# Stick-breaking attention of the prompt: softplus sums moved from TensorE matmuls to a VectorE scan along the keys

## The chip, the cores and the metric

The kernel runs on one core of a Trainium2 chip. The metric is the device time of one execution in microseconds (us). TensorE does the matmuls into PSUM, VectorE and ScalarE read PSUM and SBUF, GpSimd works on SBUF, and SyncE issues the transfers. Each engine works through a queue of its own in order and waits on semaphores.

## The reference, cut to what matters

Two request groups go through two layers. Layer 1 is a stick-breaking attention over 16 heads of 64 columns; the prompt group has 512 positions. For each query, the weight of a key is a sigmoid of its logit, times the chance that no later key (nearer to the query) has taken the stick:

```python
z = jnp.einsum('bqhd,bkhd->bhqk', qi, k32) * scale + bias32
mask = (k_pos[None, :] < pi[:, None])[None, None]
log_1mb = jnp.where(mask, jax.nn.log_sigmoid(-z), 0.0)
after = lax.cumsum(log_1mb, axis=3, reverse=True) - log_1mb
w = jnp.where(mask, jnp.exp(jax.nn.log_sigmoid(z) + after), 0.0)
return jnp.einsum('bhqk,bkhd->bqhd', w, v32)
```

With softplus(z) = max(z, 0) + ln(1 + exp(-|z|)), the weight is exp(z minus the sum of softplus over this key and all later ones that the query sees). The output times silu(gate) goes through a projection.

## The kernel before

All matmuls of the two layers use weights in panels of 128 columns. A panel is loaded by SyncE into a ring of four slots, scaled by GpSimd (L684), split into a high and a low part by ScalarE (`w_hi`, L838) and VectorE (`w_lo`, L1590), and TensorE multiplies it in 48 matmuls of 272 columns (L1147).

Prompt attention goes over 8 pairs of heads. A step for pair i has four rounds, j = 0 to 3 (`QB` is 4). In round j the dense panel j of pair i (keys, values, queries, gate) is multiplied in two halves, and around it stands the attention of pair i - 1. TensorE's queue in round j: first half of the panel; logits of round j + 1 (`logits`, L1348, with the triangle mask at L1351); second half; values of round j - 1 (`values`, L1381); in rounds 1 and 2 the turn of keys or values into rows (`turn_prompt`, L1327); then the softplus sums of round j (`after`, L1365 and L1368). In round 3 the logits between the halves are those of round 0 of the next pair.

Logits stand in one of two PSUM slots (`z_ring`, by j % 2), keys on partitions and queries along the columns. Round j takes key block 3 - j, counted from the end, and all queries that may see it, (j + 1) x 128 columns. ScalarE makes the absolute value, Exp and Ln (`logs`, L998, L1003, L1007); VectorE makes max(z, 0) (`relu_z`, L1857), adds both and splits the sum in a high and a low part for TensorE (`softplus`, L1868 to L1871). The sum over later keys runs over partitions, so it is made by matmuls with a triangle and with a full matrix of -1, added onto the logits in the same PSUM slot. ScalarE takes the exponential from there (`weights`, L1014), and the result, keys on partitions, goes straight into the values matmul.

VectorE's queue in round j: `relu_z` of round j + 1, copying the dense panel out (`evacuate`, L1912 to L1926), `softplus` of round j + 1, the low part of a later weight panel (L1590), and in round 0 the gated output (`out_gated`, `o_s`, L1879), in round 1 its low part (`out_low`, `act_lo`, L1886) and the turned keys (`k_nat`, L1893), in round 2 the turned values (`vb_nat`, L1893). ScalarE's queue in round j: `logs` of round j + 1, the high part of a weight panel (L838), `weights` of round j, in round 0 the high part of the gated output (`out_hi`, `act_hi`, L1045), and behind round 3 the silu of the gate (L1034) with two loads of its function tables.

The dense panel has one accumulator, `acc[0]`; the next panel starts when VectorE has copied the last one out. The first step has no attention, the second no output to gate, and the last (pair 7) has no dense panel. Behind it come the sample group's attention, which reads 33.5 MB of pages, and the two projections.

Of the kernel before, what the change touches and what calls it, by code (L numbers as in the profile page):

```python
# [72 lines left out]
def build(nc, x_prompt, x_sample, cache_k, cache_v, page_table, p_prompt, p_sample, g_norm, w_in_a, ln_v_g,  # L73
# [54 lines left out]
    with ExitStack() as ctx:  # L128
# [26 lines left out]
        negtri_r = place("negtri_r", [P, P], F32R)  # L155
        negones_r = place("negones_r", [P, P], F32R)
# [99 lines left out]
        soft_hi = place("soft_hi", [P, 2, (QB * (QB + 1) // 2 + 1) * P], F32R, at)  # L256
        soft_lo = place("soft_lo", [P, 2, (QB * (QB + 1) // 2 + 1) * P], F32R, at)
        absz = [place(f"absz{n}", [P, 2, (QB - 1 + n) * P], F32, at) for n in range(2)]
        relz = [place(f"relz{n}", [P, 2, (QB - 1 + n) * P], F32, at) for n in range(2)]
        wts = place("wts", [P, 2, TP], F32, at)  # L260
        o_s = place("o_s", [P, TP], F32, at)
# [48 lines left out]
        zb = [ctx.enter_context(nc.psum_tensor(f"zb{n}", [P, 512], F32)) for n in range(2)]  # L310
# [3 lines left out]
        z_ring = [zb, [acc[1][:, 0, :], acc[1][:, 1, :]]]  # L314
# [80 lines left out]
        soft_done = sem("soft_done")  # L395
        soft_split = sem("soft_split")
        after_done = sem("after_done")
# [34 lines left out]
        N_CONST = 19  # L432
# [21 lines left out]

        def soft_at(j, par):

            return (j * (j + 1) // 2 if j > 0 else par * (QB * (QB + 1) // 2)) * P
# [164 lines left out]
        def _(pool):  # L622
# [31 lines left out]
                               pattern=[[-1, P]], channel_multiplier=1).then_inc(const_set, 1)  # L654
# [7 lines left out]
            pool.tensor_copy(negtri_r[:, :], negtri[:, :]).then_inc(const_set, 1)  # L662
            pool.tensor_copy(negones_r[:, :], negones[:, :]).then_inc(const_set, 1)
# [161 lines left out]
        def _(act):  # L825
# [163 lines left out]
            blk, wblk, opair, ah = Count(), Count(), Count(), Count()  # L989

            def logs(j, a):

                w = (j + 1) * P
                z = [absz[j % 2][:, e, 0:w] for e in range(2)]
                for e in range(2):
                    blk.step()
                    wait_apart(act, z_full, blk.now())
                    nc.scalar.activation(z[e], z_ring[j % 2][e][:, 0:w], ACT.Abs, bias=bias_of(a, e))\  # L998
                        .then_inc(act_step, 1)
                    ah.step()  # L1000
                for e in range(2):
                    act.wait_ge(act_step, ah.now(e - 1))
                    nc.scalar.activation(z[e], z[e], ACT.Exp, scale=-1.0).then_inc(act_step, 1)  # L1003
                ah.step(2)
                for e in range(2):
                    act.wait_ge(act_step, ah.now(e - 1))
                    nc.scalar.activation(z[e], z[e], ACT.Ln, bias=1.0).then_inc(log_done, 1)  # L1007

            def weights(j, a):
                w = (j + 1) * P  # L1010
                for e in range(2):
                    wblk.step()
                    wait_apart(act, after_done, wblk.now())
                    nc.scalar.activation(wts[:, e, 0:w], z_ring[j % 2][e][:, 0:w], ACT.Exp, bias=bias_of(a, e))\  # L1014
                        .then_inc(exp_done, 1)

            def pair_step(i, par, dense, att, prev):

                for j in range(QB):
                    if att and j < QB - 1:  # L1020
                        logs(j + 1, i - 1)
# [4 lines left out]
                    if att:  # L1026
                        weights(j, i - 1)
# [10 lines left out]
                else:  # L1038
                    accs.step(2)
# [10 lines left out]
            with repeat(act, NP // 2 - 1, (panel, 8), (blk, 4 * QB), (wblk, 4 * QB), (ah, 8 * QB), (accs, 8),  # L1050
                        (opair, 2)) as m:
# [76 lines left out]
        def _(pe):  # L1128
            panel, accs, blk = Count(), Count(), Count()
# [256 lines left out]
            def pair_step(par, dense, att, prev, first=False):  # L1386

                for j in range(QB):
# [24 lines left out]
                    if att:  # L1413
                        after(j, 1 - par)
# [692 lines left out]
```

## Time and profile before

| | us |
|---|---|
| three runs | 1105.69, 1109.45, 1112.38 |
| their median | 1109.45 |
| the profiled execution (its span) | 1108.5 |
| TensorE busy in that span | 1057.6 |
| VectorE busy | 588.1 |
| ScalarE busy | 419.4 |
| GpSimd busy | 227.5 |
| five steady pairs of the prompt attention (624 to 816) | 192 |

The span is the profiled execution's own time, from its first to its last instruction; nothing else of that execution is measured. Busy times are counted over the whole span, so they say little about one stage: TensorE, for instance, is busy all the time in the dense stages and less in the last pair of the attention.

### The profile page before, as it was taken

What the parts mean: (1) busy time and instruction counts of PE and PEld (TensorE: products, weight loads), DVE (VectorE), ACT (ScalarE), POOL (GpSimd) and SP (SyncE); (2) the same over time, 40 slices, a digit from 0 to 9 for tenths busy, and PEclk for the clock granted to TensorE, in tenths of its full rate; (3) what the DMA queues carried; (4) which work ended last, traced back from release to release, by engine and by line L of the source; (5) the groups of instructions that cost most, each with busy time, mean ns of one, the idle gap of its engine ahead of it and who ended that gap; (6) DMA issues with size and microseconds to landing.
All of it is one profiled execution on the core that took longest, in us unless ns stands there. A gap on an engine that the chain in (4) does not pass through costs nothing.

```text
span 1108.5 us, 20424 instructions
## 1 busy us (share of the span) xinstructions
PE 1057.6 (95%) x7928; PEld 966.7 (87%) x7928; DVE 588.1 (53%) x883; ACT 419.4 (38%) x686; POOL 227.5 (21%) x198
## 2 busy tenths in 40 slices
PE   6999989999999999999899999999987999899996
PEld 6889989999999999999888888888865766689996
DVE  6544464443334446655676786677665233246634
ACT  5111154442133332432345546555553222222421
POOL 2000042220022223335422212210001000013231
PEclk8999989999999999999999999999997899879998
DMA  9322212223222242222122122212107788603202
GB/s 256 93 77 76 76 39 80 80 86 106 76 76 76 76 135 76 76 77 76 58 76 77 58 77 76 76 57 76 38 20 277 271 288 312 212 20 93 62 1 81
DMA packets 148268, 111.29 MB, mean 100 GB/s; under 512 B 3970, under 2 KB 138258, under 8 KB 148114
## 3 DMA queue, kind: packets, MB, share of 16 engines
q1 hardware_dynamic: 148210, 110.49, 32.5%
q8 instruction: 39, 0.64, 0.2%
q14 instruction: 19, 0.16, 0.0%
HBM read 103.53 MB, written 6.95 MB: 100 GB/s over the span
## 4 chain that ended last, share of the span: by engine, by line
PE 89%; DVE 5%; ACT 2%; issue 1%; DMA 1%; SPq 0%; POOL 0%; DVEq 0%; ACTq 0%; POOLq 0%
PE acc L1147 64%; PE acc L1443 2%; PE ob_pair L1303 2%; PE ob_pair L1381 2%; PE zb L1501 2%; PE zb L1272 1%; PE acc L1365 1%; PE ob_pair L1457 1%; PE acc L1348 1%; PE acc L1368 1%; PE zb L1492 1%; PE ob_pair L1327 1%; PE zb L1348 1%; PE zb L1466 1%; DVE vt L1698 1%
## 5 line engine op out<-in xcount | busy, mean ns | idle before, releaser
L1147 PE MATMUL acc<-act_hi,w_hi 128*128 128x272 f32 x1904 | 402.3, 293 | 8.5 <-DVE act_lo L1619 4.2
L1147 PE MATMUL acc<-act_hi,w_lo 128*128 128x272 f32 x1904 | 394.9, 289 | 0.0
L1147 PE MATMUL acc<-act_lo,w_hi 128*128 128x272 f32 x1904 | 394.7, 289 | 0.0
L1147 PEld LDWEIGHTS acc<-act_hi,w_hi 128*128 128x128 f32 x1904 | 300.7, 189 | 13.4 <-issue 8.8
L1147 PEld LDWEIGHTS acc<-act_lo,w_hi 128*128 128x128 f32 x1904 | 300.9, 190 | 0.0
L1147 PEld LDWEIGHTS acc<-act_hi,w_lo 128*128 128x128 f32 x1904 | 299.3, 190 | 0.0
L838 ACT ACTIVATE w_hi<-raw 128x1024 fp32r<-128x1024 f32 x120 | 125.5, 1051 | 149.6 <-PE acc L1147 143.7
L1590 DVE TENSOR_TENSOR w_lo<-raw,w_hi 128x1024 fp32r<-128x1024 f32 x120 | 154.2, 1286 | 16.0 <-ACT w_hi L838 14.7
L684 POOL TENSOR_TENSOR raw<-raw,cols 128x1024 f32<-128x1024 f32 x32 | 65.6, 2053 | 173.2 <-DMA raw<-in_w_kv_dram 89.8
L746 POOL TENSOR_TENSOR u_r<-u_r,s_t 128x544 f32<-128x544 f32 x16 | 36.2, 2265 | 134.7 <-DVE s_t L1793 134.7
L932 ACT ACTIVATE g_r<-g_r 128x544 f32<-128x544 f32 x16 | 10.5, 659 | 109.5 <-DVE g_r L1799 109.5
L1799 DVE TENSOR_TENSOR g_r<-acc,rinv 128x544 f32<-128x544 f32 x16 | 11.6, 724 | 56.7 <-PE acc L1147 56.7
L1868 DVE TENSOR_TENSOR soft_hi<-relz,absz 128x128 fp32r<-128x128 f32 (+3 forms) x64 | 41.0, 641 | 1.1 <-ACT absz L1007 1.1
L1443 PEld LDWEIGHTS acc<-ident,kpage 128*128 128x128 f32 x256 | 33.7, 162 | 8.4 <-issue 5.2
L1626 DVE TENSOR_TENSOR h<-acc,h 128x544 f32 x24 | 17.4, 724 | 44.6 <-PE acc L1147 41.6
L715 POOL TENSOR_TENSOR sq_a<-h 128x544 f32<-128x544 f32 x21 | 23.0, 1094 | 87.3 <-DVE h L1842 61.6
L1698 DVE TENSOR_TENSOR vt<-acc,rinv 128x544 f32<-128x544 f32 x16 | 11.6, 724 | 53.4 <-PE acc L1147 53.4
L1619 DVE SCALAR_TENSOR_TENSOR act_lo<-h,cols,act_hi (+1 forms) x24 | 29.0, 1229 | 19.3 <-ACT act_hi L852 19.3
L1616 DVE TENSOR_TENSOR act_lo<-s_t,act_hi 128x544 f32 (+1 forms) x16 | 11.6, 726 | 51.0 <-ACT act_hi L936 51.0
L970 ACT ACTIVATE gate<-gate 128x544 f32<-128x544 f32 x16 | 10.6, 660 | 73.8 <-DVE gate L1833 73.8
L852 ACT ACTIVATE act_hi<-h,cols x16 | 12.0, 751 | 69.1 <-DVE h L1626 69.1
L1443 PE MATMUL acc<-ident,kpage 128*128 128x128 f32 x256 | 36.7, 305 | 1.1 <-DMA kpage<-in_cache_k_dram 0.8
(260 smaller groups left out, 1343.4 us busy)
## 6 DMA issues: line engine op xcount, KB each, us to landing
raw<-in_w_in_a_dram SPq DMA_DIRECT2D x48, 512.0 KB, 4.0
kpage<-in_cache_k_dram SPq DMA_DIRECT2D x32, 512.0 KB, 5.8
vpage<-in_cache_v_dram SPq DMA_DIRECT2D x32, 512.0 KB, 5.1
raw<-in_w_out_a_dram SPq DMA_DIRECT2D x16, 512.0 KB, 3.9
raw<-in_w_ple_gate_dram SPq DMA_DIRECT2D x16, 512.0 KB, 3.8
raw<-in_w_kv_dram SPq DMA_DIRECT2D x16, 512.0 KB, 3.8
raw<-in_w_in_b_dram SPq DMA_DIRECT2D x16, 512.0 KB, 3.9
raw<-in_w_out_b_dram SPq DMA_DIRECT2D x8, 512.0 KB, 5.6
```

What stands on the lines that cost most here:

```text
L684: pool.tensor_tensor(raw[:, s, :, :], raw[:, s, :, :], gain[:, :, None].to_broadcast([P, KT, P]), ALU.mult).then_inc(raw_scaled, 1)
L715: pool.tensor_tensor(sq_scratch[0][:, :], hn, hn, ALU.mult).then_inc(sq_step, 1)
L746: pool.tensor_tensor(u_r[:, :], u_r[:, :], s_t[:, :], ALU.mult).then_inc(us_done, 1)
L838: nc.scalar.activation(w_hi[:, s, :, :], raw[:, s, :, :], ACT.Copy).then_inc(hi_made, 1)
L1147: mm = pe.matmul(t[:, c, 0:TH], wt[:, s, kt, :], xt[:, kt, c * TH:(c + 1) * TH], start=start and kt == kts[0] and wt is w_hi and xt is xh, ...
L1303: mm = pe.matmul(t[:, c, 0:TH], wt[:, kt, cs], xt[:, kt, c * TH:(c + 1) * TH], start=kt == 0 and wt is wp_hi and xt is p_hi, stop=kt == PK ...
L1348: pe.matmul(z_ring[j % 2][e][:, 0:w], kt_t[r, par, kb * P:(kb + 1) * P], qt_t[r, par, kb * P:TP], start=True, stop=False, skip_group_check ...
L1443: mm = pe.transpose(t[:, m, g * P:(g + 1) * P], kpage[b % 2][:, g, (2 * two + m) * P:(2 * two + m + 1) * P], ident[:, :])
L1590: dve.tensor_tensor(w_lo[:, s, :, :], raw[:, s, :, :], w_hi[:, s, :, :].bitcast(F32), ALU.subtract)\
L1619: dve.scalar_tensor_tensor(one(act_lo[into]), one(h), gain[:, sl(n)], one(act_hi[into]).bitcast(F32), ALU.mult, ALU.subtract).then_inc(x_l ...
L1698: dve.tensor_tensor(halves(vt[:, k % 2, :]), both(t), halves(rinv[:, :]), ALU.mult)\
L1868: dve.tensor_tensor(soft_hi[:, e, a:a + w], r, z, ALU.add).then_inc(soft_done, 1)
```

## The change

Queries stand on partitions now and keys along the columns. Round j takes query block j and the keys up to it, (j + 1) x 128 columns, so each round stands alone. VectorE adds up softplus along the columns from the last key to the first with one scan instruction a head, whose two adds take max(z, 0) and the logarithm; then it subtracts the running sum from the logits in PSUM, over both heads at once, into `relz`. ScalarE takes the exponential into `wts`. The weights now have queries on partitions, so TensorE turns them by transposes, 128 x 128 each, into the PSUM slot of the logits. ScalarE copies the first head's turned weights into `wts_t` and VectorE the second head's, and `values` multiplies them block by block. Logits wait for both copies instead of the exponential.

```diff
@@ ScalarE @@
             def weights(j, a):
                 w = (j + 1) * P
+                wrd.step()
+                wait_apart(act, left_done, wrd.now())
                 for e in range(2):
-                    wblk.step()
-                    wait_apart(act, after_done, wblk.now())
-                    nc.scalar.activation(wts[:, e, 0:w], z_ring[j % 2][e][:, 0:w], ACT.Exp, bias=bias_of(a, e))\
+                    nc.scalar.activation(wts[:, e, 0:w], relz[j % 2][:, e, 0:w], ACT.Exp, bias=bias_of(a, e))\
                         .then_inc(exp_done, 1)
 
+            def turned_weights(j):
+                w = (j + 1) * P
+                erd.step()
+                wait_apart(act, w_turned, erd.now())
+                nc.scalar.activation(wts_t[j % 2][:, 0, 0:w], z_ring[j % 2][:, 0, 0:w], ACT.Copy).then_inc(wt_act, 1)
+
             def pair_step(i, par, dense, att, prev):
                 for j in range(QB):
+                    if att and j > 0:
+                        turned_weights(j - 1)
+                    if prev and j == 0:
+                        turned_weights(QB - 1)
+                    if att:
+                        weights(j, i - 1)
                     if att and j < QB - 1:
                         logs(j + 1, i - 1)
...
-                    if att:
-                        weights(j, i - 1)
                     if j == 0 and prev:
                         opair.step()
                         out_hi(i - 2)
@@ TensorE @@
             def logits(j, par):
-                kb = QB - 1 - j
                 w = (j + 1) * P
-                for e in range(2):
-                    if not (blk.reg is None and blk.now() < 4):
-                        pe.wait_ge(exp_done, blk.now(-3))
-                    blk.step()
+                if not (rnd.reg is None and rnd.now() < 2):
+                    pe.wait_ge(wt_act, rnd.now(-1))
+                    pe.wait_ge(wt_dve, rnd.now(-1))
+                rnd.step()
...
+            def turn_weights(j):
+                trd.step()
+                pe.wait_ge(exp_done, trd.now() * 2)
                 for e in range(2):
-                    wblk.step()
-                    pe.wait_ge(soft_split, wblk.now())
-                    z = z_ring[j % 2][e]
-                    for soft in (soft_hi, soft_lo):
-                        for later in range(j):
-                            lw = (later + 1) * P
-                            at0 = soft_at(later, par)
-                            pe.matmul(z[:, w - lw:w], negones_r[:, :], soft[:, e, at0:at0 + lw], start=False,
-                                      stop=False, skip_group_check=True)
-                        at0 = soft_at(j, par)
-                        mm = pe.matmul(z[:, 0:w], negtri_r[:, :], soft[:, e, at0:at0 + w],
-                                       start=False, stop=soft is soft_lo, skip_group_check=True)
-                    mm.then_inc(after_done, 1)
+                    for kb in range(j + 1):
+                        mm = pe.transpose(z_ring[j % 2][:, e, kb * P:(kb + 1) * P], wts[:, e, kb * P:(kb + 1) * P],
+                                          ident[:, :])
+                mm.then_inc(w_turned, 1)
...
+                for kb in range(j + 1):
+                    for e in range(2):
+                        r = slice(e * DH, (e + 1) * DH)
+                        mm = pe.matmul(o_bank[r, j * P:(j + 1) * P], vb_nat[:, par, kb, r],
+                                       wts_t[j % 2][:, e, kb * P:(kb + 1) * P], start=kb == 0, stop=kb == j,
+                                       skip_group_check=True)
@@ VectorE @@
+            def suffix_sums(j):
                 w = (j + 1) * P
-                a = soft_at(j, par)
+                srd.step()
+                dve.wait_ge(rel_done, srd.now() * 2)
+                dve.wait_ge(log_done, srd.now())
                 for e in range(2):
...
-                    dve.tensor_tensor(soft_hi[:, e, a:a + w], r, z, ALU.add).then_inc(soft_done, 1)
-                    dve.tensor_tensor(r, r, z, ALU.add).then_inc(soft_done, 1)
-                    dve.wait_ge(soft_done, blk.now() * 2)
-                    dve.tensor_tensor(soft_lo[:, e, a:a + w], r, soft_hi[:, e, a:a + w].bitcast(F32), ALU.subtract)\
-                        .then_inc(soft_split, 1)
+                    r, z = relz[j % 2][:, e, 0:w][:, ::-1], absz[j % 2][:, e, 0:w][:, ::-1]
+                    dve.tensor_tensor_scan(z, r, z, 0.0, ALU.add, ALU.add).then_inc(scanned, 1)
+                dve.wait_ge(scanned, srd.now() * 2)
+                dve.tensor_tensor(relz[j % 2][:, :, 0:w], z_ring[j % 2][:, :, 0:w], absz[j % 2][:, :, 0:w],
+                                  ALU.subtract).then_inc(left_done, 1)
+
+            def turned_weights(j):
+                w = (j + 1) * P
+                erd.step()
+                dve.wait_ge(w_turned, erd.now())
+                dve.tensor_copy(wts_t[j % 2][:, 1, 0:w], z_ring[j % 2][:, 1, 0:w]).then_inc(wt_dve, 1)
 
             def pair_step(i, par, dense, att, prev, stored, first=False):
                 for j in range(QB):
+                    if att and j > 0:
+                        turned_weights(j - 1)
+                    if prev and j == 0:
+                        turned_weights(QB - 1)
                     if att and j < QB - 1:
                         relu_z(j + 1, i - 1)
```

The rest follows: `logs` makes Exp and Ln over both heads in one instruction, the triangle mask is turned, the splits `soft_hi` and `soft_lo` and two constant matrices are gone, and each engine's last step copies one more round.

TensorE, end of round 1 in the loop over pairs, before: the turned keys, the sums of round 1, then the next panel.

```order
L1327 MATMUL ob_pair<-ident,kt_t 128x128 [waits turn_read]
L1327 MATMUL ob_pair<-ident,kt_t 128x128 x3
L1359 REGISTER_ALU
L1365 MATMUL acc<-soft_hi,negones_r 128x128 [waits soft_split]
L1368 MATMUL acc<-soft_hi,negtri_r 128x256
L1365 MATMUL acc<-soft_lo,negones_r 128x128
L1368 MATMUL acc<-soft_lo,negtri_r 128x256
L1359 REGISTER_ALU
L1365 MATMUL acc<-soft_hi,negones_r 128x128 [waits soft_split]
L1368 MATMUL acc<-soft_hi,negtri_r 128x256
L1365 MATMUL acc<-soft_lo,negones_r 128x128
L1368 MATMUL acc<-soft_lo,negtri_r 128x256
```

The same place in the change; behind the transposes of the weights the next panel begins, and the last row is the logits of round 3 inside that panel (the first half of the panel, eleven rows, is left out ahead of it).

```order
L1330 MATMUL ob_pair<-ident,kt_t 128x128 [waits turn_read]
L1330 MATMUL ob_pair<-ident,kt_t 128x128 x3
L1359 ISA
L1362 MATMUL acc<-ident,wts 128x128 [waits exp_done]
L1362 MATMUL acc<-ident,wts 128x128 x3
L1387 REGISTER_ALU
L1319 REGISTER_ALU [waits lo_made]
L1150 MATMUL acc<-act_hi_77,w_hi 128x272 [waits acc_read]
...
L1351 MATMUL acc<-kt_t,qt_t 128x512 [waits wt_dve,wt_act]
L1351 MATMUL acc<-kt_t,qt_t 128x512
L1354 MATMUL acc<-unseen,ident_b 128x128 x2
```

The matmuls of the sums, which waited for VectorE's split, became four transposes that wait for ScalarE, and the logits now wait for two engines.

VectorE, from the sums of round 2 to the start of round 2's own queue, before.

```order
L1871 TENSOR_TENSOR soft_lo<-relz_119,soft_hi 128x384 [waits soft_done]
L1590 TENSOR_TENSOR w_lo<-raw,w_hi 128x1024 [waits hi_made]
L1883 REGISTER_ALU
L1886 ISA [waits o_hi,o_read]
L1886 TENSOR_TENSOR act_lo_78<-o_s,act_hi_77 128x512
L1950 ISA
L1892 ISA [waits kv_out0]
L1893 COPY k_nat<-ob_pair 128x512 [waits turned]
L1856 REGISTER_ALU
L1857 TENSOR_SCALAR relz_120<-acc,bias 128x512 [waits act_step]
```

The same stretch in the change; the scan is listed as SCALAR_TENSOR_TENSOR `absz`<-`relz`,`absz`.

```order
L1865 SCALAR_TENSOR_TENSOR absz_113<-relz_115,absz_113 128x384 [waits log_done,rel_done]
L1865 SCALAR_TENSOR_TENSOR absz_113<-relz_115,absz_113 128x384
L1867 TENSOR_TENSOR relz_115<-zb_pair,absz_113 128x768 [waits scanned]
L1587 TENSOR_TENSOR w_lo<-raw,w_hi 128x1024 [waits hi_made]
L1885 REGISTER_ALU
L1888 ISA [waits o_hi,o_read]
L1888 TENSOR_TENSOR act_lo_76<-o_s,act_hi_75 128x512
L1956 ISA
L1894 ISA [waits kv_out0]
L1895 COPY k_nat<-ob_pair 128x512 [waits turned]
L1874 COPY wts_t_119<-acc 128x256 [waits w_turned]
L1854 TENSOR_SCALAR relz_116<-acc,bias 128x512 [waits act_step]
```

The copy of round 1's turned weights stands behind the scans, the weight split, `act_lo` and `k_nat`, ahead of the next `relz`.

ScalarE, from the weight split of round 0 to the absolute values of round 2, before.

```order
L838 ACTIVATE w_hi<-raw 128x1024 [waits panel_done]
L324 REGISTER_ALU
L1014 ACTIVATE wts<-zb,bias 128x128 [waits after_done,const_set]
L324 REGISTER_ALU
L1014 ACTIVATE wts<-zb,bias 128x128 [waits after_done,const_set]
L324 REGISTER_ALU
L1045 ISA [waits o_read,const_set]
L1045 ACTIVATE act_hi_77<-o_s 128x512
L324 REGISTER_ALU
L998 ACTIVATE absz_117<-zb,bias 128x384 [waits z_full,const_set]
```

And in the change.

```order
L832 ACTIVATE w_hi<-raw 128x1024 [waits panel_done]
L322 REGISTER_ALU
L1048 ISA [waits o_read,const_set]
L1048 ACTIVATE act_hi_75<-o_s 128x512
L1013 ACTIVATE wts_t_118<-zb_pair 128x128 [waits w_turned,const_set]
L1006 ACTIVATE wts<-relz_116,bias 128x256 [waits left_done,const_set]
L1006 ACTIVATE wts<-relz_116,bias 128x256
L322 ISA
L992 ACTIVATE absz_113<-zb_pair,bias 128x384 [waits z_full,const_set] x2
```

The copy of round 0's turned weights stands behind `act_hi`, which waits for VectorE's `o_s`.

## Rows read from the trace of the kernel before

**Rows 1.** Busy time by stretch, from steady pair to last: start:end, length, then each engine's busy time (instructions), clock

```profile
core 0: us, PE busy (x) PEld busy (x) DVE busy (x) ACT busy (x) POOL busy (x), PEclk, DMA share, GB/s
624.00:816.00 192.00, 192.00 (x1414) 165.94 (x1415) 132.78 (x243) 106.51 (x205) 31.43 (x15) 1.00 0.22 65
```

**Rows 2.** Timeline of TensorE over one pair: start, length, instruction, count

```profile
627.36 0.41 PE L1147 MATMUL acc<-act_hi,w_hi 128*128 128x272 f32 x2
...
634.35 1.08 PE L1381 MATMUL ob_pair<-wts,vb_nat 128*64 128x512 f32 x4
635.36 0.33 PE L1368 MATMUL zb<-soft_hi,negtri_r 128*128 128x128 f32 x1
...
635.86 0.47 PE L1147 MATMUL acc<-act_hi,w_hi 128*128 128x272 f32 x2
...
639.02 0.92 PE L1348 MATMUL zb<-qt_t,kt_t 64*128 64x384 f32 x4
...
643.14 0.44 PE L1381 MATMUL ob_pair<-wts,vb_nat 128*64 128x128 f32 x4
643.51 0.66 PE L1327 MATMUL ob_pair<-ident,kt_t 128*128 128x128 f32 x4
643.92 0.31 PE L1365 MATMUL acc<-soft_hi,negones_r 128*128 128x128 f32 x1
...
644.92 0.41 PE L1147 MATMUL acc<-act_hi,w_hi 128*128 128x272 f32 x2
...
652.34 0.65 PE L1381 MATMUL ob_pair<-wts,vb_nat 128*64 128x256 f32 x4
...
653.34 0.48 PE L1365 MATMUL zb<-soft_hi,negones_r 128*128 128x128 f32 x2
...
655.04 0.41 PE L1147 MATMUL acc<-act_hi,w_hi 128*128 128x272 f32 x2
...
661.84 0.87 PE L1381 MATMUL ob_pair<-wts,vb_nat 128*64 128x384 f32 x4
662.64 0.67 PE L1365 MATMUL acc<-soft_hi,negones_r 128*128 128x128 f32 x3
...
665.29 0.41 PE L1147 MATMUL acc<-act_hi,w_hi 128*128 128x272 f32 x2
```

**Rows 3.** Timeline of VectorE behind round 2's panel

```profile
652.54 0.19 DVE L1920 SCALAR_TENSOR_TENSOR qts<-acc,rinv 128x32 f32 x1 [1.00 <-PE acc L1147]
...
653.28 2.23 DVE L1868 TENSOR_TENSOR soft_hi<-relz,absz 128x512 fp32r<-128x512 f32 x1
...
658.68 1.22 DVE L1590 TENSOR_TENSOR w_lo<-raw,w_hi 128x1024 fp32r<-128x1024 f32 x1
659.82 0.68 DVE L1893 COPY vb_nat<-ob_pair 128x512 f32<-128x512 f32 x1
```

**Rows 4.** Instructions grouped by line and shape, 590 to 804: busy us, mean ns

```profile
L1014 ACT ACTIVATE wts<-zb,bias 128x128 f32<-128x128 f32 x12 | 3.7, 363 | 7.4 <-PE zb L1368 7.4
```

**Rows 5.** Timeline of ScalarE over the silu and the gated output

```profile
666.27 1.28 ACT L1034 ACT_TABLE_LOAD   x1
...
669.63 0.84 ACT L998 ACTIVATE absz<-acc,bias 128x256 f32<-128x256 f32 x2
...
677.53 0.63 ACT L1045 ACTIVATE act_hi<-o_s 128x512 f32 x1 [3.05 <-DVE o_s L1879]
```

**Rows 6.** Timeline of TensorE in the first pair, idle time and its releaser in brackets

```profile
535.53 0.66 PE L1327 MATMUL ob_pair<-ident,kt_t 128*128 128x128 f32 x4 [1.88 <-DVE kt_t L1913]
```

**Rows 7.** Busy time by stretch behind two idle times of TensorE, columns as in the first

```profile
536.80:540.20 3.40, 3.40 (x18) 3.40 (x18) 2.27 (x3) 0.00 (x0) 0.00 (x0) 0.55 0.59 170
...
837.20:840.60 3.40, 3.27 (x12) 3.08 (x13) 1.97 (x4) 0.52 (x1) 0.00 (x0) 0.50 0.85 261
```

**Rows 8.** Timeline of TensorE in the last pair

```profile
813.63 0.87 PE L1381 MATMUL ob_pair<-wts,vb_nat 128*64 128x384 f32 x4
...
836.00 0.87 PE L1381 MATMUL ob_pair<-wts,vb_nat 128*64 128x384 f32 x4 [1.92 <-ACT wts L1014]
...
843.17 1.98 PE L1381 MATMUL ob_pair<-wts,vb_nat 128*64 128x512 f32 x4 [0.78 <-ACT wts L1014]
```

More of the change, by code:

```diff
@@ L260, in build @@
         wts = place("wts", [P, 2, TP], F32, at)
+        wts_t = [place(f"wts_t{n}", [P, 2, (QB - 1 + n) * P], F32, at) for n in range(2)]
         o_s = place("o_s", [P, TP], F32, at)
@@ L999, in logs @@
                         .then_inc(act_step, 1)
-                    ah.step()
-                for e in range(2):
-                    act.wait_ge(act_step, ah.now(e - 1))
-                    nc.scalar.activation(z[e], z[e], ACT.Exp, scale=-1.0).then_inc(act_step, 1)
                 ah.step(2)
-                for e in range(2):
-                    act.wait_ge(act_step, ah.now(e - 1))
-                    nc.scalar.activation(z[e], z[e], ACT.Ln, bias=1.0).then_inc(log_done, 1)
+                act.wait_ge(act_step, ah.now())
@@ L1009, in weights @@
+                nc.scalar.activation(z, z, ACT.Exp, scale=-1.0).then_inc(act_step, 1)
+                ah.step()
+                act.wait_ge(act_step, ah.now())
+                nc.scalar.activation(z, z, ACT.Ln, bias=1.0).then_inc(log_done, 1)
             def weights(j, a):
                 w = (j + 1) * P
+                wrd.step()
+                wait_apart(act, left_done, wrd.now())
                 for e in range(2):
-                    wblk.step()
-                    wait_apart(act, after_done, wblk.now())
@@ L1372, in values @@
             def values(j, par):
-                kb = QB - 1 - j
-                w = (j + 1) * P
-                pe.wait_ge(exp_done, wblk.now())
+                vrd.step()
+                pe.wait_ge(wt_act, vrd.now())
+                pe.wait_ge(wt_dve, vrd.now())
                 if j == 0:
@@ L1378, in values @@
                     pe.wait_ge(o_read, opair.now(1))
-                for e in range(2):
-                    r = slice(e * DH, (e + 1) * DH)
-                    mm = pe.matmul(o_bank[r, kb * P:TP], vb_nat[:, par, kb, r], wts[:, e, 0:w],
-                                   start=kb == QB - 1, stop=kb == 0, skip_group_check=True)
+                for kb in range(j + 1):
[3 more added lines that the diff above has]
+                                       wts_t[j % 2][:, e, kb * P:(kb + 1) * P], start=kb == 0, stop=kb == j,
+                                       skip_group_check=True)
                 if j == QB - 1:
@@ L1961, in _ @@
             pair_step(1, 1, True, True, False, None)
-            with repeat(dve, NP // 2 - 1, (panel, 8), (done, 8), (accs, 8), (turns, 4), (blk, 4 * QB),
-                        (opair, 2)) as m:
+            with repeat(dve, NP // 2 - 1, (panel, 8), (done, 8), (accs, 8), (turns, 4), (rnd, 2 * QB), (srd, 2 * QB),
+                        (erd, 2 * QB), (opair, 2)) as m:
                 pair_step(m * 2 + 2, 0, True, True, True, m * 32 + 32)
```

75 lines of the change are left out of this document (33 added, 42 removed).

## The prediction

> **What bounds the kernel now.** I read the busy time by stretch first. In five steady pairs of the prompt attention TensorE is busy for the whole 192 us at full clock, while VectorE works 133 us and ScalarE 107 [rows 1]. So here TensorE sets the pace, and a matmul taken away is time won, as long as no other engine becomes late. Then I read TensorE's timeline over one pair, to price its parts. A pair runs from 627.36 to 665.29, 37.93 us, in four rounds; a round is one dense panel in two halves, the logits of the next round between them, and values, turns and the softplus sums (L1365, L1368) behind it [rows 2]. Call E the moment the dense panel ends: 634.35, 643.14, 652.34 and 661.84 for rounds 0 to 3. Last I read VectorE's and ScalarE's timelines behind E, since the change hangs new work there.
>
> **What goes and what comes on TensorE.** The sums go: 0.50, 1.00, 1.70 and 2.65 us behind the four rounds (635.36 to 635.86, 643.92 to 644.92, 653.34 to 655.04, 662.64 to 665.29), 5.85 a pair [rows 2]. Transposes of the weights come: 2, 4, 6 and 8 of 128x128. Four such of the keys take 0.41 (643.51 to 643.92), so these take 0.21, 0.41, 0.62 and 0.82, together 2.06. The values keep their columns, but in 10 pieces of 128 a head instead of 4. Kept at 0 here: four matmul rows of 128 columns take 0.37 (643.14 to 643.51) and of 512 take 1.01, so 10 x 0.37 less the 2.77 of now would be 0.9 at most, and it would fall into the waits found next. Logits and the triangle mask keep their sizes. ScalarE's Exp and Ln go over both heads at once, and GpSimd makes two constants fewer at the start; both cost nothing here, since ScalarE is busy 107 us of 192 and the constants are made long before. TensorE alone would save 5.85 - 2.06 = 3.79 a pair.
>
> **The wait that the change adds.** Logits of round j+1 overwrite the PSUM slot in which round j-1's weights now lie turned, so they wait until both ScalarE and VectorE have copied those out. Behind that wait on TensorE stands the second half of the dense panel, and behind that the next E. Up to now only the exponentials on ScalarE had to be done, and no wait showed. When is TensorE there? From E over values, turns, transposes and the first half, 3.16 for 635.86 to 639.02 (I take 3.10 to 3.16): at E + 4.38, 4.29, 4.72 and 4.72 after rounds 0 to 3. For round 0 that is 639.02 - 634.35 - 0.50 + 0.21 [rows 2].
>
> When are the copies done? On VectorE each stands at the end of the round's queue. From rows: its first read of the panel starts 0.20 after E, and it is free for the sums at E + 0.94. The split of the weights holds it 1.14 (658.68 to 659.82). One pass over 512 columns lasts 0.68 and one over 1024 lasts 1.22, so a column costs 1.05 ns, and as 1.14 is 0.08 under 1.22, an instruction of n columns holds the queue for 0.07 and n times that [rows 3]. A handoff to another engine is taken as the 0.20.
>
> *The scan* has no row in the trace. From below: one add a column as in the sums of now, 0.61 for 512 columns. From above: it does two adds a column, and each needs the total of the column before, so it may take two passes, 1.14 for 512. I take the upper one, since two dependent adds are nearer to two add rows than to one. The sums of a round are then two scans and a subtraction over both heads: 1.83 for 256 columns, 2.64 for 384, 3.42 for 512; with the lower price 0.53, 0.80 and 1.06 less. The six adds that go held VectorE from 653.28 to 658.68, 5.40, of which one stretched add is 2.23 [rows 3]; without the stretch that is about 3.8, so its load hardly changes. What changes is that TensorE now waits behind it.
>
> The Trainium skill has a rule on just this (DVE: opcode table, instruction layouts, handler registers and perf-mode slots, section Datapath and trigger behaviour): the built-in scan feeds its result back to an earlier stage and runs at half throughput. No row here shows it. By it the sum comes out as with the upper price; by one add a column it would be the 1113 below.
>
> - After round 0: ScalarE's copy stands behind its write of `act_hi`, which waits for VectorE's `o_s`. 0.94 + 1.83 + 1.14 + 0.68 (o_s, as the copies of 512) + 0.20 + 0.63 [rows 5] + 0.36 for a PSUM read of 128 columns [rows 4] + 0.20 = E + 5.98. TensorE waits 1.60.
> - After round 1: 0.94 + 2.64 + 1.14 + 0.60 (`act_lo`) + 0.60 (`k_nat`) + 0.42 (the copy) + 0.20 = E + 6.54: 2.25.
> - After round 2: 0.94 + 3.42 + 1.14 + 0.60 (`vb_nat`) + 0.55 + 0.20 = E + 6.85: 2.13.
> - After round 3: ScalarE loads its silu table first; 666.27 to 669.63 is 3.36 for both table loads and the silu [rows 5]. 0.94 + 0.20 + 3.36 + 0.63 + 0.20 = E + 5.33: 0.61.
>
> Together 6.59 against 3.79 saved: a pair gets 2.80 longer. Six pairs make 16.8. The first attention step has neither `o_s` nor `act_lo`, so it waits 0.02, 1.65 and 2.13 and loses 1.8 by the fourth round.
>
> **The tail.** The last pair has no dense work to hide behind. Now it runs from E = 813.63 to the last values, 843.17 + 1.98, which is 31.5 [rows 8]. Laid out with the same prices: logits of round 1 at E + 5.3, its scan and subtraction done at 10.2; logits 2 at 12.5, done at 19.4; VectorE's copy of the sample's values, 1024 columns, stands before round 1's weights, so logits 3 come at 21.8 and their subtraction ends at 30.2; exponentials, transposes, copies and values reach 34.6 at full clock, 36 at the half clock of now. I take 3.5 more; 1 with the lower scan price.
>
> **The clock.** In the first pair TensorE stood idle for 1.88 us until 535.53 [rows 6], and from 536.8 to 540.2 the clock granted was 0.55 of full speed, nearly all of it at 1.2 GHz; after an idle time of 1.92 until 836.00 [rows 8] it was 0.50 [rows 7]. Such a stretch loses 0.45 x 3.4 = 1.5 us, here in the dense half that the next E waits for. Thirteen of the new waits are over 2 us (rounds 1 and 2; in the first step only round 2). I let ten of them cost it, since not every idle time need be followed by it: 15. From below none (0), from above all twenty over 1.5 us (30).
>
> **Sum.** 1.8 + 16.8 + 3.5 + 15 = 37.1. The profiled execution spans 1108.5, which is 0.95 under the median of the three runs, 1109.45; against its own time the sum is 1145.6, and on the median 1147.
>
> **The rivals.**
> - *The scan costs one add.* The copies come 0.53, 0.80 and 1.06 earlier; the waits shrink to 1.07, 1.45, 1.07 and 0.61, 4.20 a pair, 0.41 more than is saved. 0 + 6 x 0.41 + 1 = 3.5, and none of the waits reaches the 1.88 that lowered the clock: 1113. For it: the adds are as many as in the removed rows. Against it: each depends on the last.
> - *No wait at all, so faster.* If VectorE's queue came free before E + 4.3, TensorE would keep its 3.79: six pairs 22.7, the first step 2.0, less 3.5 in the tail gives 1088. That decides where sums, split and copies together take under 3.4 us after rounds 1 and 2; the split and the two or three copies alone take 2.3 to 2.8. Against it stands that VectorE now comes to `vb_nat` only at 659.82, 7.5 after E; without any sum it would still be at 2.1.
> - *The clock falls at every wait.* 22.1 + 30 = 52: 1162. For it: two idle times of this length, and both lowered it. Against it: 1.60 is shorter than either.
> - The stretched add of 2.23, above, is 1.6 over its neighbours. If a scan is stretched like that once a pair on the waiting path, 1.6 x 7 = 11 come on top; that lies inside the upper cases.
>
> **How the numbers follow.** My forecast, with its own range of 1131 (clock never falls) to 1156, has 0.62; the clock at every wait or a stretched scan, 1156 to 1170, 0.14; the cheap scan, 1106 to 1125, 0.15; faster, 1086 to 1104, 0.07; 0.02 lies elsewhere. For 8 in 10 the range goes from 1112 to 1166. About 0.5% (5.5 us) is what a measurement can tell from no change: below it lies the faster case, 0.07; within it half of the cheap scan's range, 0.07; slower 0.86.
>
> **What would show it.** TensorE's timeline should show gaps before the logits in the middle of a dense panel, about 1.6, 2.2, 2.1 and 0.6 us in rounds 1, 2, 3 and 0, released by VectorE's copies after rounds 1 and 2 and by ScalarE's after rounds 0 and 3. A scan of 512 columns should last 1.1 to 1.2. A pair should take 40.7 where the clock holds and up to 3 more where it falls to 1.2 GHz. TensorE's transposes should stay near 0.10 each. A scan of 0.6 us, gaps under 1 us, or logits that find their slot free would prove me wrong.

## The result, and the profile after

The changed kernel took 1143.38 us (median of 4 runs, 1141.76 to 1143.53), the one before, measured beside it, 1108.49: ratio 1.030, 95% interval [1.029, 1.032]. It is slower, as forecast, 4 us below the 1147 of the forecast. The profiled execution spans 1141.6 us, 33.1 more than before (the medians differ by 34.9); the mean granted clock of TensorE went from 0.967 to 0.951.

First the waits of TensorE from 530 to 880 us, the stretch of the prompt attention (who waited <- for whom: us in total, times, longest). L1351 is the logits, L1376 the values, L1874 VectorE's copy of the turned weights and L1013 ScalarE's.

```profile
PE acc L1351 <- DVE wts_t L1874: 20.3, 9, 4.6
PE zb_pair L1351 <- DVE wts_t L1874: 19.3, 9, 4.0
PE zb_pair L1351 <- ACT wts_t L1013: 7.5, 6, 1.3
PE ob_pair L1376 <- DVE wts_t L1874: 6.0, 2, 5.2
```

All four lines are waits for copies that did not exist before; together they make 53 us, 36.5 of it in the steps with a dense panel, where TensorE was busy throughout in steady pairs [rows 1], and 16.6 in the last rounds behind them. Where they stand in a pair is in TensorE's timeline (start, length, instruction, count, in brackets the idle time before it and its releaser); it answers to [rows 2].

```profile
684.64 1.09 PE L1376 MATMUL ob_pair<-wts_t,vb_nat 128*64 128x128 f32 x16
...
690.36 0.92 PE L1351 MATMUL zb_pair<-kt_t,qt_t 64*128 64x384 f32 x4 [1.25 <-ACT wts_t L1013]
...
701.02 1.13 PE L1351 MATMUL acc<-kt_t,qt_t 64*128 64x512 f32 x4 [2.07 <-DVE wts_t L1874]
...
705.37 0.66 PE L1376 MATMUL ob_pair<-wts_t,vb_nat 128*64 128x128 f32 x8
...
712.23 0.49 PE L1351 MATMUL zb_pair<-kt_t,qt_t 64*128 64x128 f32 x4 [1.95 <-DVE wts_t L1874]
...
717.46 0.88 PE L1376 MATMUL ob_pair<-wts_t,vb_nat 128*64 128x128 f32 x12
718.27 1.09 PE L1362 MATMUL acc<-ident,wts 128*128 128x128 f32 x8
719.12 0.49 PE L1150 MATMUL acc<-act_hi,w_hi 128*128 128x272 f32 x2
...
722.29 0.70 PE L1351 MATMUL acc<-kt_t,qt_t 64*128 64x256 f32 x4
```

The waits after rounds 0, 1 and 2 are 1.25, 2.07 and 1.95 us (forecast 1.60, 2.25, 2.13); the one after round 3, forecast at 0.61, is not there. Next, busy time by stretch over two whole pairs, each from one E of round 0 to the next, with the clock behind the five engines; it answers to [rows 1]. (Of the pairs left out, one is like the first, 41.56, and one like the second, 43.09.)

```profile
684.64:726.21 41.57, 36.29 (x286) 32.52 (x285) 24.84 (x39) 22.91 (x38) 7.41 (x5) 0.96 0.22 63
...
767.77:810.87 43.10, 37.80 (x285) 33.50 (x284) 24.84 (x39) 22.89 (x38) 1.98 (x2) 0.92 0.26 73
```

TensorE is now busy for 36 or 38 us of a pair instead of all of it, and VectorE, for which it waits, only for 25 of 42, 60%, less than the 69% of [rows 1]. So its load as a whole does not explain the waits; that the copy's place in its queue does is tested by the experiments. And the pairs have two lengths, 41.57 and 43.1, with clocks of 0.96 and 0.92. The two stretches ahead of and behind the logits at 712.23 show why (same columns): TensorE has had 1.95 us of idle time, and then it gets 0.55 of full speed, nearly all at the lower level of 1.2 GHz.

```profile
710.20:713.30 3.10, 1.15 (x10) 0.98 (x10) 1.89 (x3) 1.33 (x3) 0.00 (x0) 0.94 0.28 74
713.30:716.70 3.40, 3.40 (x18) 3.40 (x17) 0.61 (x2) 3.32 (x6) 1.52 (x1) 0.55 0.29 86
```

The shorter pairs have one such fall, the longer ones two; with the one of the pair before, one in the first attention step (behind a wait of 1.66 us) and one in the last rounds there are nine.

VectorE's queue behind the panel of round 2 shows the new work in order (it answers to [rows 3]); the last row gives the mean of a scan of 512 columns between 590 and 804 us (busy us, mean ns).

```profile
705.56 0.19 DVE L1922 SCALAR_TENSOR_TENSOR qts<-acc,rinv 128x32 f32 x1 [1.02 <-PE acc L1150]
705.67 0.71 DVE L1923 SCALAR_TENSOR_TENSOR qt_t<-acc,rinv 128x544 f32<-128x544 f32 x1
706.30 2.33 DVE L1865 TENSOR_TENSOR_SCAN absz<-relz,absz 128x512 f32<-128x512 f32 x2
708.66 1.23 DVE L1867 TENSOR_TENSOR relz<-acc,absz 128x1024 f32<-128x1024 f32 x1
709.81 1.22 DVE L1587 TENSOR_TENSOR w_lo<-raw,w_hi 128x1024 fp32r<-128x1024 f32 x1
710.94 0.68 DVE L1895 COPY vb_nat<-ob_pair 128x512 f32<-128x512 f32 x1
711.54 0.55 DVE L1874 COPY wts_t<-zb_pair 128x384 f32<-128x384 f32 x1
```

```profile
L1865 DVE TENSOR_TENSOR_SCAN absz<-relz,absz 128x512 f32<-128x512 f32 x10 | 11.6, 1207 | 0.0
```

The panel ends at 705.37. The copy that frees the slot is the last one and ends at 712.09; TensorE's logits go at 712.23. No instruction of this queue waits behind the first: the queue is simply this long.

The last part of the attention in TensorE's timeline, without dense work between, answers to [rows 8]:

```profile
843.65 0.88 PE L1376 MATMUL ob_pair<-wts_t,vb_nat 128*64 128x128 f32 x12
...
854.70 1.65 PE L1351 MATMUL zb_pair<-kt_t,qt_t 64*128 64x384 f32 x4 [4.04 <-DVE wts_t L1874]
...
864.51 2.08 PE L1351 MATMUL acc<-kt_t,qt_t 64*128 64x512 f32 x4 [4.56 <-DVE wts_t L1874]
...
874.60 1.54 PE L1376 MATMUL ob_pair<-wts_t,vb_nat 128*64 128x128 f32 x12 [5.16 <-DVE wts_t L1874]
...
878.92 1.98 PE L1376 MATMUL ob_pair<-wts_t,vb_nat 128*64 128x128 f32 x16 [0.88 <-DVE wts_t L1874]
```

From E to the end of the last values it takes 37.25 us, 31.5 before. So up to this E the kernel has lost 843.65 - 813.63 = 30.0 us, over the tail 5.75 more, and behind it, to the end of the span, 2.6 come back, since the spans differ by only 33.1.

### The profile page after: what moved, and what is told of

It is laid out like the page before. It is cut to its first block, busy times and chain, and to the rows that moved or that the text cites. A ratio compares the mean times of both kernels' runs of the same rounds, so it can differ in the third digit from the quotient of the medians.

```text
span 1141.6 us, 20223 instructions
## 1 busy us (share of the span) xinstructions
PE 1044.4 (91%) x7960; PEld 962.0 (84%) x7960; DVE 579.5 (51%) x819; ACT 433.0 (38%) x654; POOL 223.6 (20%) x196
## 4 chain that ended last, share of the span: by engine, by line
PE 78%; DVE 14%; issue 4%; ACT 2%; DMA 1%; SPq 0%; DVEq 0%; POOL 0%; ACTq 0%; POOLq 0%
PE acc L1150 58%; DVE absz L1865 4%; DVE w_lo L1587 2%; PE ob_pair L1306 2%; PE acc L1440 2%; PE zb_pair L1498 1%; PE acc L1351 1%; PE zb_pair L1275 1%; PE ob_pair L1454 1%; PE zb_pair L1351 1%; PE zb_pair L1463 1%; PE zb_pair L1489 1%; PE zb_pair L1474 1%; DVE vt L1695 1%; PE ob_pair L1489 1%
## 5 line engine op out<-in xcount | busy, mean ns | idle before, releaser
L1150 PE MATMUL acc<-act_hi,w_hi 128*128 128x272 f32 x1904 | 409.7, 297 | 9.3 <-DVE act_lo L1616 4.8
L1150 PE MATMUL acc<-act_lo,w_hi 128*128 128x272 f32 x1904 | 399.2, 292 | 0.0
L1150 PE MATMUL acc<-act_hi,w_lo 128*128 128x272 f32 x1904 | 399.0, 291 | 0.0
L1150 PEld LDWEIGHTS acc<-act_hi,w_hi 128*128 128x128 f32 x1904 | 304.8, 193 | 14.1 <-issue 9.7
L1150 PEld LDWEIGHTS acc<-act_lo,w_hi 128*128 128x128 f32 x1904 | 306.1, 193 | 0.0
L1150 PEld LDWEIGHTS acc<-act_hi,w_lo 128*128 128x128 f32 x1904 | 303.3, 192 | 0.0
L1587 DVE TENSOR_TENSOR w_lo<-raw,w_hi 128x1024 fp32r<-128x1024 f32 x120 | 154.0, 1284 | 16.1 <-ACT w_hi L832 14.8
L678 POOL TENSOR_TENSOR raw<-raw,cols 128x1024 f32<-128x1024 f32 x32 | 61.9, 1938 | 194.4 <-DMA raw<-in_w_kv_dram 102.0
L1865 DVE TENSOR_TENSOR_SCAN absz<-relz,absz 128x128 f32<-128x128 f32 (+3 forms) x64 | 52.9, 867 | 3.4 <-ACT absz L999 3.4
L1006 ACT ACTIVATE wts<-relz,bias 128x128 f32<-128x128 f32 (+3 forms) x64 | 32.3, 552 | 38.7 <-DVE relz L1867 38.7
L709 POOL TENSOR_TENSOR sq_a<-h 128x544 f32<-128x544 f32 x21 | 23.0, 1093 | 87.2 <-DVE h L1839 61.5
L1854 DVE TENSOR_SCALAR relz<-acc,bias 128x256 f32<-128x256 f32 (+1 forms) x32 | 18.3, 613 | 38.5 <-ACT absz L992 38.5
```

What stands on the lines that cost most here:

```text
L678: pool.tensor_tensor(raw[:, s, :, :], raw[:, s, :, :], gain[:, :, None].to_broadcast([P, KT, P]), ALU.mult).then_inc(raw_scaled, 1)
L709: pool.tensor_tensor(sq_scratch[0][:, :], hn, hn, ALU.mult).then_inc(sq_step, 1)
L1006: nc.scalar.activation(wts[:, e, 0:w], relz[j % 2][:, e, 0:w], ACT.Exp, bias=bias_of(a, e))\
L1150: mm = pe.matmul(t[:, c, 0:TH], wt[:, s, kt, :], xt[:, kt, c * TH:(c + 1) * TH], start=start and kt == kts[0] and wt is w_hi and xt is xh, ...
L1587: dve.tensor_tensor(w_lo[:, s, :, :], raw[:, s, :, :], w_hi[:, s, :, :].bitcast(F32), ALU.subtract)\
L1865: dve.tensor_tensor_scan(z, r, z, 0.0, ALU.add, ALU.add).then_inc(scanned, 1)
```

## The experiments

The theory: the whole loss comes from the waits for the copies that free the logits' slot; the copies are late because of their place behind sums, split and other copies in two engines' queues, and the idle times lower TensorE's clock on top. Rivals: the scan itself is what is too slow; one engine's copies alone matter; the clock falls for another reason. Line numbers in the experiments differ by a few from those of the changed kernel. The kernel before, timed beside them, took 1108.3 us beside the first four runs and 1108.6 beside the last two.

### Both engines' copies early

VectorE's copy moves from behind sums, split and other copies to right behind the evacuation, ScalarE's from behind `act_hi` or the silu to ahead of them, behind the split. VectorE's part:

```diff
                 for j in range(QB):
-                    if att and j > 0:
-                        turned_weights(j - 1)
-                    if prev and j == 0:
-                        turned_weights(QB - 1)
                     if att and j < QB - 1:
                         relu_z(j + 1, i - 1)
...
                     if dense:
                         evacuate(j, i, par, att, first)
+                    if att:
+                        turned_weights(j)
                     if dense and j == QB - 1:
                         suffix_sums(0)
```

> The copies of the turned weights stand early in both queues: VectorE's right behind the copying out of the dense panel, ahead of the scans, ScalarE's right behind its weight split, ahead of act_hi and the silu. If the place of the copies in the queues is what holds TensorE (theory), the waits of 1.25, 2.07 and 1.97 us before the logits go, the clock stays at 2.4 GHz in the steady pairs, and a pair takes 34.1 to 35 us: 1085 us, below the kernel before. If the new work on VectorE as such is too much (rival: its whole load, not its order), the scans come late instead and the time stays above 1115. If the transposes and the added copies cost TensorE as much as the sums did (second rival), it comes out at 1108.

Measured: 1091.89 us (1090.51 to 1093.21), ratio to before 0.985 [0.983, 0.987]. So with the same sums, scans, transposes and copies the kernel is 1.5% faster than before, 51 us faster than the change as it stands. The order is what costs, and VectorE's whole load is out as a rival. It stays some 7 us behind the 1085 expected; TensorE's timeline of a round, and VectorE's and GpSimd's beside it (with the scans of the step before, at 630.70), show a part of that:

```profile
674.39 0.52 PE L1147 MATMUL acc<-act_hi,w_hi 128*128 128x272 f32 x2 [0.91 <-DVE vt_t L1916]
```

```profile
630.70 1.26 DVE L1862 TENSOR_TENSOR_SCAN absz<-relz,absz 128x256 f32<-128x256 f32 x2
...
665.22 2.68 DVE L1862 TENSOR_TENSOR_SCAN absz<-relz,absz 128x256 f32<-128x256 f32 x2
...
672.46 1.14 DVE L1851 TENSOR_SCALAR relz<-zb_pair,bias 128x384 f32<-128x384 f32 x2 [2.11 <-ACT absz L992]
```

```profile
664.87 1.90 POOL L678 TENSOR_TENSOR raw<-raw,cols 128x1024 f32<-128x1024 f32 x1 [4.89 <-DMA raw<-in_w_in_b_dram]
```

A dense panel now waits 0.91 for the evacuation (L1916, from 673.62), which stands on VectorE behind a ReLU that waits 2.11 for ScalarE. That is a wait of the old sort, a queue's order, and one step further on. But the order alone does not make it: in the step before, the ReLU waits as long (2.12, until 636.54) and no product does. What differs is the two scans, 2.68 us beside an instruction of GpSimd instead of 1.26: the ReLU starts 8.95 after E (663.51) instead of 7.55 (E = 628.99). The three steps with such a stretch of these scans (2.84, 2.68 and 2.92) are the three whose panel waits (1.06, 0.91 and 1.15).

### Only one engine's copies early

The same edit on VectorE alone, then on ScalarE alone.

> Only VectorE's copy stands early. Theory: the waits of rounds 1 and 2 go and the falls of the clock with them, the 1.25 us before the logits of round 2 stay, since ScalarE's copy still stands behind act_hi: about 7.5 us above the run with both, 1093 us. Rival (ScalarE's copy holds every round): no change, 1143.

Measured: 1114.64 us (1111.91 to 1117.27), ratio 1.005 [1.003, 1.007]; the expectation of 1093 failed by 22 us. The waits after rounds 1 and 2 are gone, as expected, but those for ScalarE grew, and one after round 3 came up. TensorE's waits from 530 to 880 us, and the two places in its and ScalarE's timelines:

```profile
PE zb_pair L1351 <- ACT wts_t L1013: 16.2, 7, 2.8
PE acc L1351 <- ACT wts_t L1013: 8.8, 7, 3.4
```

```profile
668.20 0.70 PE L1351 MATMUL acc<-kt_t,qt_t 64*128 64x256 f32 x4 [0.92 <-ACT wts_t L1013]
```

```profile
677.82 0.63 ACT L1048 ACTIVATE act_hi<-o_s 128x512 f32 x1 [5.54 <-DVE o_s L1881]
678.35 0.26 ACT L1013 ACTIVATE wts_t<-zb_pair 128x128 f32<-128x128 f32 x1
```

VectorE's early copy itself pushes `o_s` back (it starts at 676.95, 4.85 after E, and at 688.65, 4.01 after E, in the changed kernel), and ScalarE's copy stands behind `act_hi`, which waits for `o_s`: `act_hi` starts 5.72 after E (672.10) where it was 4.87 in the changed kernel (689.51 - 684.64). I had left the wait for ScalarE at its 1.25; it is not a constant but the end of a chain through the queue that I changed.

> Only ScalarE's copy stands early. Theory: the wait of 1.25 us shrinks by about 0.7 to VectorE's own copy of that round, the waits of about 2 us and the clock stay: 1139 us. Rival (ScalarE's copy holds every round): the waits go, 1100 or less.

Measured: 1136.75 us (1133.71 to 1140.29), ratio 1.026 [1.023, 1.029], about as expected. No logits wait for ScalarE any more, but VectorE's copies, late as before, take nearly all of it:

```profile
PE zb_pair L1348 <- DVE wts_t L1871: 22.3, 15, 4.8
PE acc L1348 <- DVE wts_t L1871: 21.6, 9, 5.3
```

One part of the expectation failed: the waits of about 2 us stay, but behind the two of a pair the clock now falls once, six times in all instead of nine.

So neither engine alone is the cause: the slot is free when both have copied, and moving one alone brings back 29 or 7 us of the 51.

### An add in place of the scan

```diff
-                    dve.tensor_tensor_scan(z, r, z, 0.0, ALU.add, ALU.add).then_inc(scanned, 1)
+                    dve.tensor_tensor(z, r, z, ALU.add).then_inc(scanned, 1)
```

This leaves the running sum out, and so tells what the scan costs over a plain add.

> Each scan is replaced by one plain add of the same two tiles; the running sum is left out. Theory: the sums come 0.60, 0.87 and 1.1 us earlier, the waits shrink to about 0.65, 1.2 and 0.9 us, which is 2.55 a pair, and none is long enough for the clock to fall, which gives back eight or nine times 1.55: 1112 us. If the clock does not hang on the length of the waits (rival): 1125. If the scan is no part of what TensorE waits for (rival): 1143.

Measured: 1112.01 us (1109.42 to 1114.87), ratio 1.004 [1.002, 1.006]: the figure of the first rival of the prediction, the cheap scan (1113). The add of 512 columns takes 0.684 where the scan takes 1.207 (mean from 590 to 804 us), so the upper bound of the forecast was the right one. The Trainium skill's rule that the built-in scan runs at half throughput (DVE: opcode table, instruction layouts, handler registers and perf-mode slots, section Datapath and trigger behaviour) agrees with these numbers: from 256 to 512 columns the scan gets 0.53 longer (from 0.673) and the add 0.27 (from 0.417). The waits shrink to these, in TensorE's timeline:

```profile
674.77 0.92 PE L1351 MATMUL zb_pair<-kt_t,qt_t 64*128 64x384 f32 x4 [0.74 <-ACT wts_t L1013]
...
684.64 1.13 PE L1351 MATMUL acc<-kt_t,qt_t 64*128 64x512 f32 x4 [1.29 <-DVE wts_t L1874]
...
694.80 0.49 PE L1351 MATMUL zb_pair<-kt_t,qt_t 64*128 64x128 f32 x4 [0.90 <-DVE wts_t L1874]
```

which is 2.93 a pair (the three waits of the expectation add up to 2.75, not 2.55), and the clock holds over all steady pairs (busy time by stretch, the clock behind the five engines):

```profile
594.00:807.00 213.00, 196.22 (x1603) 174.50 (x1601) 128.52 (x223) 128.00 (x206) 32.97 (x18) 1.00 0.22 64
```

Behind waits of 0.74 to 1.29 us it does not fall; behind those of 1.95 and 2.07 it falls once or twice a pair. So the rival that the scan is too slow isn't out: the scan's price and the copy's place make one and the same wait, and a plain add (31 us less) or early copies (51 us less) each undo it for the most part.

### Zeros in the wait

To part the waits from the clock, 16 matmuls on a tile of zeros (set by GpSimd at the start) go into the open accumulator ahead of the logits that wait about 2 us:

```diff
+                    if dense and att and j > 1:
+                        for n in range(16):
+                            pe.matmul(t[:, n % 2, 0:256], ident_b[:, :], zeros_b[:, :], start=False, stop=False,
+                                      skip_group_check=True)
                     if att and j < QB - 1:
                         logits(j + 1, 1 - par)
```

> The changed kernel with 16 matmuls of 256 columns whose moving tile is all zeros, added into the open accumulator ahead of the logits of rounds 2 and 3 of each step, so that TensorE has something to do while those logits wait 2.07 and 1.95 us. The result is the same. 16 of them last about 1.7 us (estimate, from 0.28 for two of 128 columns and 1.13 for four of 512), less than the waits. Theory A (the falls of the clock come from these idle times and cost 1.55 us each, 9 of them from 566 to 843): no fall in the steady pairs, pairs of about 40.0 instead of 41.5 to 43.1, 1143.4 - 14 = 1129 us. Rival B (the falls have another cause, or zeros don't hold the clock): falls as before, 1143 us. Rival C (the filling does not fit into the waits and pushes the logits): one us or more per pair later, 1145 us or more.

Measured: 1128.22 us (1125.65 to 1132.86), ratio 1.018 [1.015, 1.022]. Theory A holds. TensorE's timeline, and busy time by stretch:

```profile
651.00 1.92 PE L1395 MATMUL acc<-zeros_b,ident_b 128*128 128x256 bf16 x16
653.23 1.13 PE L1353 MATMUL acc<-kt_t,qt_t 64*128 64x512 f32 x4 [0.31 <-DVE wts_t L1880]
...
676.88 1.09 PE L1378 MATMUL ob_pair<-wts_t,vb_nat 128*64 128x128 f32 x16
...
716.91 1.09 PE L1378 MATMUL ob_pair<-wts_t,vb_nat 128*64 128x128 f32 x16
```

```profile
641.00:804.00 163.00, 154.76 (x1276) 136.71 (x1275) 100.68 (x158) 93.51 (x153) 24.70 (x13) 1.00 0.23 68
```

The logits go no earlier in their pair, the zeros only fill the time until then, and still a pair takes 40.03 (716.91 - 676.88) instead of 41.57 or 43.1, at full clock throughout. So a fall costs 41.57 - 40.03 = 1.54 us, nine of them 13.9, and the medians differ by 15. Without the idle time the falls are gone; the rival of another cause is out.

The length of one wait does not decide whether the clock falls, though. In the changed kernel it fell behind one of 1.66 us (565.00) and held behind one of 1.88 (537.22). With VectorE's copy alone early, TensorE waits 1.99 to 2.53 us for ScalarE once in each of six pairs, and the clock falls behind one of them only; over the last four it holds (TensorE's timeline, and busy time by stretch):

```profile
678.66 0.92 PE L1351 MATMUL zb_pair<-kt_t,qt_t 64*128 64x384 f32 x4 [2.09 <-ACT wts_t L1013]
```

```profile
648.00:815.00 167.00, 154.93 (x1271) 137.87 (x1269) 119.79 (x175) 101.18 (x164) 22.80 (x12) 1.00 0.22 63
```

What decides it, these runs leave open.

### The early copies, with one ReLU behind the evacuation

In round 1 alone VectorE's ReLU moves behind the evacuation and the copy, on top of both engines' copies early:

```diff
+                    late = dense and att and j == 1
-                    if att and j < QB - 1:
+                    if att and j < QB - 1 and not late:
                         relu_z(j + 1, i - 1)
...
                     if att:
                         turned_weights(j)
+                    if late:
+                        relu_z(j + 1, i - 1)
```

> Both engines' copies early, and in round 1 of a step VectorE's ReLU of the next logits moved behind the evacuation and the copy. In the kernel with both copies early the ReLU there waits 2.11 us for ScalarE's absolute values (672.46), the evacuation of the values panel stands behind it, and the next panel's products wait 0.91 us for that (674.39); such waits are 3.1 us in three steps, and 0.8 and 0.9 more in two other places. Theory A (it is only the order on VectorE): these three waits go, the suffix sums of that round start no later than now because the ReLU had been the last of the three anyway: 1091.9 - 3 = 1089 us, at most 1087. Rival B (the sums of round 2 start about 1 us later and the turning of its weights waits for them): 1092 us or more.

Measured: 1090.11 us (1089.33 to 1090.81), ratio 0.982 [0.980, 0.985], beside 0.985 [0.983, 0.987] without the edit: in the direction expected, but the intervals overlap, so the gain over it is not established. The waits for L1916 are gone from the trace; in their place stand four of 0.19 to 0.42 after round 3, for the evacuation of the gate (L1925).

It is the fastest kernel measured here, 1.8% under the kernel before.

## Why the prediction was right

The forecast was 37.1 us more, the profiled spans differ by 33.1. The mechanism is the one forecast; that the sum came so near owes something to luck, since its errors have opposite signs. Forecast and found: the first step 1.8 and 3.7, six pairs 16.8 and 12.3, the clock 15 and 13.9, the tail 3.5 and 5.75, behind the tail 0 and -2.6. By its steps:

- **The wait that takes the saved time.** Right in place, releaser and cause. Waits of 5.27 a pair stand against 6.59 forecast. The three waits that are there are 0.35, 0.18 and 0.18 shorter than forecast; the other 0.61 is the wait after round 3: I let ScalarE start its two table loads and the silu only when its input was ready, but the first load runs ahead of that, as ScalarE's timeline shows:

```profile
715.58 1.28 ACT L1036 ACT_TABLE_LOAD   x1
718.33 0.63 ACT L1036 ACTIVATE silu_g<-gb_r 128x512 f32<-128x512 f32 x1 [1.46 <-DVE gb_r L1928]
...
720.39 0.60 ACT L1013 ACTIVATE wts_t<-acc 128x512 f32<-128x512 f32 x1
```

- **What TensorE saves.** A pair of 41.57 less the waits and one fall of the clock is 34.8, so it saves 37.93 - 34.8 = 3.2, not 3.79. The transposes take 0.85 for eight (718.27 to 719.12; forecast 0.82) and the values 0.81 for twelve pieces of 128 (717.46 to 718.27), as they did for four of 384 (0.80 in [rows 2]), so keeping them at 0 was right. What was missing is the change of kind. The first products behind transposes last 0.49 and are 0.33 ahead of the next (719.12 to 719.45); behind the sums they lasted 0.41, in round 0 alone 0.47 [rows 2]. That is 0.08 in three rounds and 0.02 in one. The turns of keys and of values, with transposes behind them, take 0.49 and 0.50 instead of 0.41 (694.85 to 695.34, 705.95 to 706.45). With both copies early, a pair without any wait takes 34.52 (628.99 to 663.51 in that trace), so TensorE saves 3.41. The last 0.2 lies in the waits: the listed idle time starts at the end of a product listed as 0.41 long, while without a wait the logits start 0.34 behind its start (721.95 to 722.29), so each of three waits costs 0.07 more.
- **Pair by pair** that is 5.27 - 3.2 = 2.1 longer, 2.8 forecast. Up to E of the last pair the kernel lost 30.0; nine falls at 1.54 are 13.9 of it, and 16.1 is left for waits less savings, where 1.8 + 16.8 = 18.6 was forecast: 12.3 in six pairs (843.65 - 591.31 from one E of round 3 to the last, against 813.63 - 585.95, less eight falls) and 3.7 in the first step.
- **The first step** was under-sized. Its first logits wait 1.66 where 0.02 was forecast, and a fall of the clock follows. Here the rival of the stretched scan is in part true, once on the waiting path and not once a pair: beside GpSimd's scaling of weights two scans of 256 columns take 2.92 us, where two of 0.673 make 1.35, and the logits wait for the copy behind them (timeline of the three engines).

```profile
559.88 2.92 DVE L1865 TENSOR_TENSOR_SCAN absz<-relz,absz 128x256 f32<-128x256 f32 x2
560.00 2.25 POOL L678 TENSOR_TENSOR raw<-raw,cols 128x1024 f32<-128x1024 f32 x1 [6.47 <-DMA raw<-in_w_in_b_dram]
...
565.00 0.92 PE L1351 MATMUL zb_pair<-kt_t,qt_t 64*128 64x384 f32 x4 [1.66 <-DVE wts_t L1874]
```

- **The clock.** Ten falls at 1.5 forecast, nine at 1.54 found; the zeros show that they come from the idle time. The price was read from rows, but the count was a guess and near by luck: ten of thirteen waits over 2 us were to cost a fall, and the nine came behind four waits of 2.07, four of 1.95 to 1.97 and one of 1.66. The rival of a fall at every wait is out, and so is that without any (1143 as it stands; 1128 with the zeros, where the forecast put 1131 for a clock that never falls).
- **The scan.** Two passes a column, as taken: 2.33 for two of 512. The rival of the cheap scan had the right price for its own case (1113 and 1112), though not by its steps: its waits are 2.93 a pair, where it laid out 4.20.
- **The tail** was under-sized: 5.75 more instead of 3.5. Laid out at E + 12.5 and 21.8, the second and third logits come a little earlier (854.70 and 864.51, E + 11.1 and + 20.9), but from there to the end it takes 16.4 us, and the layout had 12.8 at full clock (34.6 - 21.8) and 14.2 at half. Its waits are longer than the layout's, and the clock is low over it, as the stretch shows:

```profile
848.00:883.00 35.00, 20.37 (x118) 13.83 (x117) 18.15 (x25) 14.22 (x25) 0.00 (x0) 0.62 0.37 128
```

  What each of the two makes of the 2.3 us no run tells.
- **After the tail** 2.6 us come back that the forecast did not have. Nearly all of it goes with the clock: from the last values to the end of the span, the same 1795 matmuls keep TensorE busy for 243.31 us at a mean clock of 0.91 in the kernel before, and for 240.83 at 0.93 in the changed one. Why the clock is lower there in the kernel before is open.
- **The rival of a faster kernel** (1088, if the copies came before TensorE needs them) is what the early copies made true, at 1092 and 1090. Its price was right; this kernel's order of the copies ruled it out.

## What to carry to other kernels

When work moves from the engine that sets the pace to one with idle time, do not compare busy shares: lay out the second engine's queue and ask where in it stands the instruction for which the first one waits. A copy that frees a shared slot belongs ahead of everything that nobody waits for yet, and on every engine that takes part, because a slot is as late as the last of them. Where the clock fell behind a wait of about 2 us, that cost 1.5 us more, so a wait that seems to eat only what was saved can turn a gain into a loss; it fell behind some waits of that length and not behind others.

## What was not expected of the hardware

- Matmuls on zeros into an open accumulator held the full clock over 163 us when they stood in those waits (1.00 against 0.92 to 0.96).
- A scan next to GpSimd's scaling of weights is stretched: two of 256 columns took 2.68 us while GpSimd's instruction ran (665.22 and 664.87 above), and 1.26 in the step before without it. The split, with both inputs in SBUF too, took 2.64 instead of 1.22 (658.41, beside GpSimd's instruction from 658.07). The Trainium skill (SBUF — State Buffer, section Who interferes with whom) says that a VectorE instruction with two SBUF inputs contends with a GpSimd instruction that reads SBUF; these rows agree for the scan as well.
- ScalarE's table load did not wait for what its activation waits for: it ended at 716.86 and the silu followed only at 718.33.
